# The front of a hybrid mixer layer on transposed input: fused scaling, squares summed by a constant matrix, modulation weights in blocks

**Profile.** The page is one execution under the profiler, slowest core; times in us unless marked ns, Lnnn a source line. Parts: engine busy times, 40 slices in busy tenths (PEclk is TensorE's granted clock), DMA queues, the critical chain, the costliest instruction groups (busy, mean ns, idle before and its releaser), DMA issues.

```text
span 868.2 us, 9916 instructions
## 1 busy us (share of the span) xinstructions
PE 772.1 (89%) x3468; PEld 614.3 (71%) x3468; DVE 517.9 (60%) x716; ACT 455.3 (52%) x749; POOL 393.0 (45%) x405
## 2 busy tenths in 40 slices
PE   6596898999779889889998899699989699999996
PEld 2275687888668768777776787477668478888885
DVE  4389752646873878595776333665534477666633
ACT  4265642887755875766774675334525253434311
POOL 0268553475555763765546446424300235252521
PEclk9897899999988999999998999899999999999999
DMA  9994013245524254343443123344328765858541
GB/s 367 352 298 136 25 38 122 61 105 134 157 70 119 72 165 152 107 129 102 147 143 103 55 92 112 110 134 134 107 80 322 243 222 183 286 170 264 172 134 74
DMA packets 89073, 130.09 MB, mean 150 GB/s; under 512 B 22752, under 2 KB 54112, under 8 KB 87488
## 3 DMA queue, kind: packets, MB, share of 16 engines
q1 hardware_dynamic: 84656, 115.44, 40.7%
q0 software_dynamic: 4368, 14.03, 5.8%
HBM read 91.17 MB, written 38.27 MB: 149 GB/s over the span
## 4 chain that ended last, share of the span: by engine, by line
PE 44%; ACT 15%; DVE 14%; issue 10%; POOL 7%; DMA 6%; SPq 4%; ACTq 0%; POOLq 0%; DVEq 0%
PE bank L1443 14%; PE bank L1444 14%; PE bank L1445 14%; SPq L403 2%; ACT L942 2%; ACT Qb L943 2%; DVE Qb L1267 2%; ACT bank L944 2%; ACT Ib L930 2%; DMA wraw<-in_w_in 2%; DVE gacc L1120 1%; DVE xg L1153 1%; DVE xc L1120 1%; DVE xTl L1171 1%; DVE Ib L1257 1%
## 5 line engine op out<-in xcount | busy, mean ns | idle before, releaser
L1443 PE MATMUL bank<-xTh,wh 128*128 128x512 f32 (+1 forms) x592 | 239.3, 404 | 40.8 <-ACT ustage L917 11.6
L1445 PE MATMUL bank<-xTh,wl 128*128 128x512 f32 (+1 forms) x592 | 236.1, 399 | 0.0
L1444 PE MATMUL bank<-xTl,wh 128*128 128x512 f32 x576 | 231.9, 403 | 0.0
L1443 PEld LDWEIGHTS bank<-xTh,wh 128*128 128x128 f32 x592 | 116.1, 196 | 68.9 <-issue 42.2
L1445 PEld LDWEIGHTS bank<-xTh,wl 128*128 128x128 f32 x592 | 115.5, 195 | 24.7
L1444 PEld LDWEIGHTS bank<-xTl,wh 128*128 128x128 f32 x576 | 112.9, 196 | 23.8 <-issue 0.2
L1443 PE MATMUL bank<-xTh 128*128 128x512 f32 (+1 forms) x272 | 106.8, 392 | 14.1 <-DVE xTl L1391 7.2
L1445 PE MATMUL bank<-xTh,xTl 128*128 128x512 f32 x256 | 99.9, 390 | 0.0
L1444 PE MATMUL bank<-xTl,xTh 128*128 128x512 f32 x256 | 99.7, 390 | 0.0
L917 ACT ACTIVATE ustage<-bank 128x512 f32<-128x512 f32 x56 | 33.5, 600 | 120.1 <-PE bank L1445 116.0
L569 POOL TENSOR_SCALAR xTh<-yb 128x512 fp32r<-128x512 f32 x32 | 19.8, 619 | 122.1 <-DVE yb L1389 122.1
(11 more groups left out here) (189 smaller groups left out, 1520.1 us busy)
## 6 DMA issues: line engine op xcount, KB each, us to landing
scratch_u<-ustage SPq DMA_DIRECT2D x72, 256.0 KB, 2.9
wraw<-in_w_in SPq DMA_DIRECT2D x18, 512.0 KB, 4.2
wm<-in_w_mod SPq DMA_DIRECT2D x8, 1024.0 KB, 11.7
xg<-in_x SPq DMA_DIRECT2D x16, 512.0 KB, 8.8
yb<-scratch_y SPq DMA_DIRECT2D x32, 256.0 KB, 3.1
gb<-scratch_u SPq DMA_DIRECT2D x32, 256.0 KB, 4.4
xres<-in_x SPq DMA_DIRECT2D x16, 512.0 KB, 4.8
out<-tout SPq DMA_DIRECT2D x16, 512.0 KB, 2.9
```

The costliest lines, as they stand in the source:

```text
L1443: mm(out, wh_, xh_, start=first, stop=False)
L1444: mm(out, wh_, xl_, start=False, stop=False)
L1445: return mm(out, wl_, xh_, start=False, stop=last)
```

**Timings so far.**

| what | value |
|---|---|
| median of 3 runs | 868.83 us (864.6 to 872.73) |
| profiled execution: time, span | 870.05 us, 868.2 us |
| TensorE products busy | 772.1 us (89%) |
| VectorE / ScalarE / GpSimd busy | 517.9 / 455.3 / 393.0 us |
| mean granted TensorE clock | 0.956 of full |
| stretch 0 to 46 us: TensorE, VectorE busy; DMA share | 30.6, 18.8 us; 1.01 |
| stretch 46 to 82 us: TensorE, VectorE busy; DMA share | 25.5, 32.9 us; 0.76 |
| stretch 82 to 100 us: the same | 14.3, 15.9 us; 0.15 |
| stretch 108 to 140 us: the same | 32.0, 14.4 us; 0.19 |

**Reference program.**

```python
x = x + pos_embed_2d(n)[None]      # first 512 columns by row t // 64, last 512 by column t % 64
sh_x, sc_x, gt_x = modulation(c, w_mod, b_mod)       # silu(c) @ w_mod + b_mod, split in 3
sh_c, sc_c, gt_c = modulation(c_ctx, w_mod, b_mod)
hx = rmsnorm(x, g_pre) * (1 + sc_x) + sh_x
hc = rmsnorm(ctx, g_pre) * (1 + sc_c) + sh_c
ux = einsum('bnd,de->bne', hx, w_in)                 # 2304 columns: 18 tiles of 128
vc_lru = einsum('bnd,de->bne', hc, w_in[:, :512])    # 4 tiles
...                                                  # LRU, pooling and conformer branches
x = x + gt_x * rmsnorm(merge_out(...), g_post)
```

**Patch.** x and the context also come transposed from the host, so nothing is transposed on the chip in the front. The chunk order is 0, 1, 2, context, 3. Positions are added from small tables, broadcast. ScalarE squares; the two halves are added (GpSimd for later groups, VectorE for the first two); a product with a constant matrix of 1/256 sums over the partitions and leaves the sum on all of them; ScalarE takes the root, VectorE the reciprocal, 512 wide. VectorE multiplies by modulation scale and reciprocal in one pass, ScalarE adds the shift and rounds to the high part, and VectorE makes the low part in one pass. Modulation weights are loaded in blocks of scale and shift, and their products stand between the steps of the first unit. The diff, cut:

```diff
+FRONT = [(0, 0), (1, 0), (0, 1), (1, 1), (0, 2), (1, 2), ("ctx", 2), ("ctx", 3),
+         (0, 3), ("ctx", 0), (1, 3), ("ctx", 1)]
+N_FRONT = len(FRONT)
...
+        mod = bank[4:8]
+        turned, ssq = bank[3], bank[2]
...
+        GROUPS = [0, 1, 2, "ctx", 3]
...
-            def load_rows(g):
-                src = ctx if g == 0 else x[(g - 1) * CH:g * CH, :]
-                for i in range(GROUPS[g][1]):
-                    sp.dma_start(rows(g, i, 0, KD), src[i * P:(i + 1) * P, :].rearrange("p (k j) -> p k j", j=P)).then_inc(s_xin[g], 16)
...
+            def load_x(i):
+                c = GROUPS[i]
+                for k0, done in ((4, s_xb[i]), (0, s_xa[i])):
+                    src = ctx_t if c == "ctx" else x_t[c]
+                    sp.dma_start(raw(i, k0, k0 + 4), src[:, k0:k0 + 4, :]).then_inc(done, 16)
...
+            def load_wm(m):
+                j, shift = divmod(m, 2)
+                sp.dma_start(wm(m), w_mod[j if shift else 4 + j]).then_inc(s_wm[m], 16)
+
+            sp.dma_start(pcol[:], pos_colt).then_inc(s_posc, 16)
+            sp.dma_start(prow[:], pos_rowt).then_inc(s_posc, 16)
+            load_x(0)
+            load_wm(0)
+            load_wm(1)
+            load_w(0)
+            for m in range(2, 6):
+                load_wm(m)
+            sp.wait_ge(s_ssq, 1)
+            load_wm(6)
+            load_wm(7)
+            load_x(1)
+            load_w(1)
+            load_x(2)
             load_w(2)
-            load_rows(2)
-            load_pos(2)
-            load_rows(3)
             load_w(3)
-            load_rows(4)
-            load_pos(3)
+            load_x(3)
+            load_x(4)
...
-            def add_rows(gi):
-                pool.wait_ge(s_xin[gi], 16 * TPC)
-                pool.wait_ge(s_pr, 16 * gi)
-                for i in range(TPC):
-                    r = rows(gi, i, 0, KD // 2)
-                    g.tensor_tensor(out=r, in0=r, in1=slices(posr[:, i, :]), op=ALU.add).then_inc(s_pad, 1)
-
-            def hi_group(gi, ks=range(KD)):
-                a, b = group_cols(gi)
-                for k in ks:
-                    idx = 8 * gi + k
-                    pool.wait_ge(s_f, idx + 1)
-                    if gi == NCH and k == 0:
-                        pool.wait_ge(s_pu, N_CU)
-                    round_hi(xTh[:, k, a:b], fbuf[:, idx % 4, 0:b - a]).then_inc(s_hh, 1)
...
+            def add_rows(i):
+                c = GROUPS[i]
+                pool.wait_ge(s_xa[i], 16)
+                x_ = by_row(raw(i, 0, 4))
+                rows_ = prow[:, :, 8 * c:8 * c + 8]
+                g.tensor_tensor(out=x_, in0=x_, in1=rows_.unsqueeze(3).broadcast_to([P, 4, 8, 64]),
+                                op=ALU.add).then_inc(s_pad, 1)
+
+            def add_squares(i):
+                pool.wait_ge(s_sqa, i + 1)
+                pool.wait_ge(s_sqb, i + 1)
+                n = width(i)
+                g.tensor_tensor(out=sq[:, 0:4, 0:n], in0=sq[:, 0:4, 0:n], in1=sq[:, 4:8, 0:n], op=ALU.add).then_inc(s_sqs, 1)
+
+            pool.wait_ge(s_posc, 32)
+            add_rows(0)
             add_rows(1)
-            hi_group(0)
-            hi_group(1, first)
             add_rows(2)
-            hi_group(1, second)
-            add_rows(3)
-            for gi in range(2, NCH + 1):
-                hi_group(gi, first)
-                if gi + 2 <= NCH:
-                    add_rows(gi + 2)
-                hi_group(gi, second)
-
-            pool.wait_ge(s_hl, 8 * (NCH + 1))
+            add_squares(2)
+            add_squares(3)
+            add_rows(4)
+            add_squares(4)
...
+                for k0, added, arrived, done in ((4, s_pcd, s_xb, s_sqb), (0, s_pad, s_xa, s_sqa)):
+                    if GROUPS[i] == "ctx":
+                        act.wait_ge(arrived[i], 16)
                     else:
-                        act.wait_ge(s_pad, TPC * (gi - 1) + i + 1)
-                        act.wait_ge(s_pcd, TPC * (gi - 1) + i + 1)
-                    if T:
-                        act.wait_ge(s_sq, T)
-                        act.wait_ge(s_sqh, T)
-                    if i == 0 and gi:
-                        act.wait_ge(s_ssum, gi)
-                    for h, done in ((0, s_sqh), (1, s_sq)):
-                        a.activation(slices(junk[h][:]), rows(gi, i, 4 * h, 4 * h + 4), ACT.Square,
-                                     accum_out=sq2[:, 2 * i + h:2 * i + h + 1]).then_inc(done, 1)
-
-            def root(gi):
-                act.wait_ge(s_ssum, gi + 1)
-                n = GROUPS[gi][1]
-                a.activation(rst[:, 0:n], ssq[:, 0:n], ACT.Sqrt, bias=epsc, scale=1.0 / D).then_inc(s_sd, 1)
-
-            def modulate(gi, ks=range(KD)):
-                n = GROUPS[gi][1] * P
-                so = mo + (16 if gi == 0 else 0)
+                        act.wait_ge(added, GROUPS[i] + 1)
+                    a.activation(sq[:, k0:k0 + 4, 0:n], raw(i, k0, k0 + 4), ACT.Square).then_inc(done, 1)
+
+            def root(i):
...
+                a.activation(rs[:, i % 2, 0:n], ssq[:, 0:n], ACT.Sqrt, bias=epsc, scale=256.0 / D).then_inc(s_sd, 1)
+
+            def hi(i, ks):
+                so = mo + (16 if GROUPS[i] == "ctx" else 0)
                 for k in ks:
-                    idx = 8 * gi + k
-                    act.wait_ge(s_tp, idx + 1)
-                    if idx >= 4:
-                        act.wait_ge(s_hh, idx - 3)
-                        act.wait_ge(s_hl, idx - 3)
-                    a.activation(fbuf[:, idx % 4, 0:n], tp[idx % 4][:, 0:n], ACT.Identity,
-                                 scale=col(so + k), bias=col(so + 8 + k)).then_inc(s_f, 1)
+                    act.wait_ge(s_f, 8 * i + k + 1)
+                    if i == 1 and k == 0:
+                        act.wait_ge(s_mod, 8)
+                    a.activation(high(i, k), raw(i, k, k + 1)[:, 0, :], ACT.Identity, bias=col(so + 8 + k)).then_inc(s_hh, 1)
...
             w_hi(0)
             squares(0)
             root(0)
+            hi(0, first)
             w_hi(1)
+            hi(0, second)
             squares(1)
+            evac(0)
             root(1)
-            act.wait_ge(s_sc, 1)
-            modulate(0)
+            evac(1)
+            hi(1, first)
+            squares(2)
+            hi(1, second)
             w_hi(2)
-            modulate(1, first)
-            evac(0)
-            modulate(1, second)
+            evac(2)
+            root(2)
+            evac(3)
+            hi(2, first)
+            squares(3)
+            hi(2, second)
             w_hi(3)
...
-            def normalise(gi):
-                n = GROUPS[gi][1]
-                dve.wait_ge(s_sq, tiles_before(gi) + n)
-                v.tensor_tensor(out=ssq[:, 0:n], in0=sq2[:, 0:2 * n:2], in1=sq2[:, 1:2 * n:2], op=ALU.add).then_inc(s_ssum, 1)
-                dve.wait_ge(s_sd, gi + 1)
-                link(v.reciprocal(rst[:, 4:4 + n], rst[:, 0:n]))
-                for i in range(n):
-                    r = rows(gi, i, 0, KD)
-                    ins = v.tensor_scalar(r, r, rst[:, 4 + i:5 + i], None, ALU.mult)
-                ins.then_inc(s_xh, 1)
-
-            def lo_group(gi, ks=range(KD)):
-                a, b = group_cols(gi)
-                for k in ks:
-                    idx = 8 * gi + k
-                    dve.wait_ge(s_hh, idx + 1)
-                    v.tensor_tensor(out=low_place(gi, k), in0=fbuf[:, idx % 4, 0:b - a],
-                                    in1=xTh[:, k, a:b].bitcast(f32), op=ALU.subtract).then_inc(s_hl, 1)
...
+            def add_cols(i):
+                dve.wait_ge(s_xb[i], 16)
+                dve.wait_ge(s_posc, 32)
+                x_ = by_row(raw(i, 4, 8))
+                v.tensor_tensor(out=x_, in0=x_, in1=pcol[:].unsqueeze(2).broadcast_to([P, 4, 8, 64]),
+                                op=ALU.add).then_inc(s_pcd, 1)
+
+            def add_squares(i):
+                dve.wait_ge(s_sqa, i + 1)
+                dve.wait_ge(s_sqb, i + 1)
+                v.tensor_tensor(out=sq[:, 0:4, :], in0=sq[:, 0:4, :], in1=sq[:, 4:8, :], op=ALU.add).then_inc(s_sqs, 1)
+
+            def reciprocal(i):
+                dve.wait_ge(s_sd, i + 1)
+                r = rs[:, i % 2, 0:width(i)]
+                link(v.reciprocal(r, r))
+
+            def scaled(i, k):
+                so = mo + (16 if GROUPS[i] == "ctx" else 0)
+                x_ = raw(i, k, k + 1)[:, 0, :]
+                stt(x_, x_, col(so + k), rs[:, i % 2, 0:width(i)], ALU.mult, ALU.mult).then_inc(s_f, 1)
+
+            def lower(i, k):
+                so = mo + (16 if GROUPS[i] == "ctx" else 0)
+                dve.wait_ge(s_hh, 8 * i + k + 1)
+                stt(low(i, k), raw(i, k, k + 1)[:, 0, :], col(so + 8 + k), high(i, k).bitcast(f32),
+                    ALU.add, ALU.subtract).then_inc(s_hl, 1)
+            def mod_row(j):
+
+                dve.wait_ge(s_mod, 2 * j + 2)
+                if j >= 2:
+                    dve.wait_ge(s_modT, j - 1)
```

(238 more changed lines are left out.)

207 lines of the change are left out of this document (63 added, 144 removed).

**Outcome.** The edit cost 5.3% of the run time.

The kernel takes 914.39 us (median of 4 runs, 911.16 to 915.5) against 870.04 us before (4 runs): a ratio of 1.0527, 95% interval 1.0478 to 1.0577. It is slower by 5.3%, some 45 us, and all of it lies in the front.

What follows compares the result with a forecast made beforehand. The prediction took the front to be bound by when VectorE readies the last chunk: 57 + 67 + 21 = 145 us, plus 12 us of units, 157 instead of 144; 868.8 + 13 - 2 = 880 us, between 864 and 894.

Steps and rivals of the forecast that it cites:

- the delay of the front: Start of TensorE's first unit behind the front: forecast at 157 us in place of 144, shifting the rest by 13 us.
- Chunk 0 was to be ready at about 57 us: Front's start: chunk 0 ready earlier than before, at about 57 us, despite modulation blocks standing inside its first unit.
- 3.4 to 4.3 us a block: TensorE's time for each of the eight modulation blocks, said to stand inside chunk 0's first unit.
- 67 us of work on VectorE: VectorE after chunk 0: 3 x 16.8 us for chunks, 10 us for context, 7 us for weights and added squares.
- The 5.5 us for eight low parts: VectorE's cost per chunk before the change: scaling and low parts 2.7 + 5.5 = 8.2 us, against 14.4 us after.
- About 15 us of VectorE's idle time: Before chunk 1: squares, addition, a whole unit, sum, root and reciprocal stand in series, about 15 us.
- Another 6 us of idle time: Before chunk 2 and the context: the serial chain stands partly again, 6 us; with chunk 1, about 21 us idle.
- VectorE's passes were priced at 0.69 us: VectorE, each chunk: sixteen fused passes of 0.69 us and a 3.35 us reciprocal, together 14.4 us.
- 12 us of units: TensorE behind the last chunk: two latent and two context units, less the overlapping part, 12 us.
- a wait of 2.82 us for a weight tile: A weight wait that goes away, for which 2 us were taken off the forecast kernel time.
- The rival outcome: VectorE's idle time hidden, last chunk at 125 us, front ends at 137, kernel 860 us or slightly below; over 1% faster: 0.18.
- the 145 us forecast for the last low part: VectorE's last chunk ready at 57 + 67 + 21 = 145 us, which was taken to set the front's end.

**Why the prediction was wrong.**

The prediction said 880 us, between 864 and 894; 914.4 was measured. The direction was right, and so was the idea that VectorE would stand idle in a serial chain and deliver the last chunk late. But the delay of the front was put at 13 us and was 45: the idle time was mis-sized, and a cost beside GpSimd was left out.

The main cause of the slowdown is the serial chain that now stands before each group's passes on VectorE: position add, squares on ScalarE, addition of halves, sum by the constant matrix on TensorE, root, reciprocal, each placed late in a program that its engine executes in order. Without squares, additions, sums and roots for all groups but the first, with VectorE's scaling passes, low parts and reciprocals all kept, the kernel took 873.9 us, 40.5 less. With all instructions kept and only their order changed, so that each chain ran beside the group before, it took 878.4 us, and VectorE's idle time between chunk 0 and the last chunk was 5.2 us instead of 36.5. Part of the loss, 12.6 us in the trace, is time in which VectorE's passes stood still beside additions on GpSimd.

Point by point:

- Chunk 0 was to be ready at about 57 us: it was ready at 62.9 us, a miss of 6 us. Modulation products did stand inside the first unit. The prediction gave 3.4 to 4.3 us a block, of which its rows show only the 4.3 (8.58 us for two); here the first two blocks took 8.64 us together and the others 3.6 us each, and VectorE waited 11.0 us for them. But ScalarE squared chunk 0 only from 19.48 us on, behind the rounding of weight tile 0, which had landed at 18.5 us, and the first root came at 29.3 us. A small addition of VectorE in this stretch also took 1.82 us instead of 0.16, while GpSimd added positions. No run varied either, so how the 6 us divide stays open.
- From there 67 us of work on VectorE were counted: it was 65.3 us. A reciprocal took 3.35 us, as in the kernel before, and a pass 0.66 to 0.75 us against the 0.69 it was priced at. Right. (The 5.5 us for eight low parts in the kernel before, by which the prediction measured the added work, is eight times 0.69; its rows show 2.71 us for three, so 7.2 us. The forecast sum does not use it.)
- About 15 us of VectorE's idle time were expected before chunk 1, where a whole unit of TensorE stands in series: it was 3.43 + 11.44 = 14.9 us. Right, by reason too: making weight tile 1's low part early took 7.5 us off the kernel.
- Another 6 us of idle time were expected, as the chain stands partly again before chunk 2 and the context: this step failed. The waits for these two roots were 4.90 + 2.85 us. It counted none before chunk 3, where 4.52 us came; the sum there ran at a granted clock of 0.59 and lasted 6.24 us in place of 3.6. And it left out VectorE's waits for ScalarE's roundings and for high parts of weights, 9.4 us: 7.2 of them came where ScalarE was squaring the next group and could not round, 1.2 where it first stored a finished unit. In all 36.5 us of idle time stood against the forecast of 15 + 6 = 21.
- VectorE's passes were priced at 0.69 us whatever GpSimd did. This step failed as well: four passes were held until GpSimd's wide additions ended, 12.6 us. With GpSimd's additions of squares left out the kernel took 899.7 us, 14.7 less; that is the holds and this link of the chain together.
- Behind the last chunk TensorE was to have 12 us of units, and the rest to shift by the difference: 189.4 - 177.3 = 12.1 us, and the rest of the kernel kept its length, 724.2 against 723.8 us. Right, with some luck in the closeness: among the traces of all seven kernels this rest lasted 720.5 to 727.4 us.
- From the delay 2 us were taken off, for a wait of 2.82 us for a weight tile that goes away: this term failed. The wait did go away, but it lies ahead of TensorE's first unit behind the front, and the 13 us were already the difference between the starts of that unit. Nothing more was to come off.
- The rival outcome, in which VectorE's idle time is hidden and the last chunk is ready at 125 us, was not reached even with the chain left out (135.5 us, 873.9 us). VectorE's added work has a share of what remains: in that other order and with no reciprocals but the first the kernel took 873.3 us, 5.2 less than in that order alone.

The sum of it: 5.9 us from chunk 0, 15.5 from idle time, 12.6 from holds, less 1.7 of work, is 32.3 us, the distance from the 145 us forecast for the last low part to the 177.3 measured. With the 2 us of the weight wait this is the distance from 880 to 914.4 us.

What the kernel won is also there: TensorE's transposes, 15.8 us before, are gone, and chunk 0's first unit ends at 65 and not at 87 us. But the front ends with its last chunk, which VectorE delivers, so neither showed in the time.

**What to carry to other kernels.**

Before a reduction is moved from one engine's accumulator into a chain over four engines, draw the chain once with its places in each engine's program: the price is not the sum of its links but where each link stands behind other work. Start the chain of the next group before the passes of this one; here that, with one weight part made earlier, was worth 36 us with no instruction removed. And price a pass on VectorE with its neighbour: wide two-input instructions of GpSimd are best put where VectorE idles.

**What the runs showed of the hardware.**

VectorE's passes with two SBUF inputs stop while a wide GpSimd instruction runs. In the changed kernel:

```profile
99.12 4.50 POOL L603 TENSOR_TENSOR sq<-sq 128x2048 f32<-128x2048 f32 x1 [45.56 <-ACT sq L889]
99.69 4.48 DVE L1129 SCALAR_TENSOR_TENSOR xTl<-xg,sml,xTh 128x512 fp32r<-128x512 f32 x1 [3.12 <-ACT xTh L904]
104.10 0.74 DVE L1129 SCALAR_TENSOR_TENSOR xg<-xg,sml,rs 128x512 f32<-128x512 f32 x1
```

The pass started 0.57 us after GpSimd's addition and ended 0.55 us after it, about a pass's own time: it looks not slowed but stopped. The other three long passes ended 0.55, 0.55 and 0.27 us (this one 256 wide) after the GpSimd instruction beside them. The Trainium skill states this ("SBUF — State Buffer", Terms): the port pair shared by the two is held "for the full instruction", and the other side is blocked. The trace agrees: 4.48 us against 0.74. An instruction with an input in PSUM was not stopped. While GpSimd added positions, two small instructions of VectorE ran one behind the other, the first with an input in PSUM (bank), the second with two in SBUF:

```profile
42.04 3.62 POOL L596 TENSOR_TENSOR xg<-xg,prow 128x2048 f32<-128x2048 f32 x1 [25.95 <-DMA xg<-in_x_t]
```

```profile
43.66 0.16 DVE L1129 SCALAR_TENSOR_TENSOR sml<-bank,prm 128x2 f32<-128x2 f32 x1 [4.80 <-PE bank L1493]
43.85 1.82 DVE L1198 TENSOR_TENSOR sml<-sml,prm 128x2 f32<-128x2 f32 x1
```

The first took its usual 0.16 us, the second 1.82, to the end of GpSimd's instruction at 45.66.

Nor was a reciprocal stopped, in the one case at hand. In the variant with the chains placed earlier GpSimd added squares beside one, here on GpSimd's timeline and then on VectorE's:

```profile
78.78 4.50 POOL L603 TENSOR_TENSOR sq<-sq 128x2048 f32<-128x2048 f32 x1 [2.48 <-ACT sq L889]
```

```profile
78.37 3.34 DVE L1172 RECIPROCAL rs<-rs 128x512 f32<-128x512 f32 x1
81.75 2.74 DVE L1129 SCALAR_TENSOR_TENSOR xg<-xg,sml,rs 128x512 f32<-128x512 f32 x2
```

It had begun 0.4 us before GpSimd's addition and lasted 3.34 us as elsewhere, and the two passes behind it took 2.74 us instead of 1.42. By the Trainium skill ("GPSIMD Engine Reference", Specifications) the two engines contend where VectorE's instruction has two SBUF inputs or runs in a two-port mode; the trace agrees for two SBUF inputs, and the reciprocal, which has one, fits it.

TensorE's clock followed its idle time. From 146 to 155 us it did nothing and its granted clock was 0.57, near the lower level of 1.2 GHz; the sum of squares behind it, from 155.7 to 162.1 us, ran at 0.59 and took 6.24 us, where the one at 109.61 us, straight behind a unit and at 0.98, took 3.65 us. So the chain's idle time also lengthened one of the chain's own links, by 2.6 us. The same is seen ahead of the sum at 109.61 us: TensorE had stood idle for 10.14 us, and the twelve products from 104.23 us on ran at 0.50 and took 5.4 us, where twelve such products from 115.18 us on took 2.7.
